# Where waits stand in a two-layer diffusion trunk, and attention denominators summed every second round

## The chip, the cores and the metric

The kernel runs on the 8 cores of one Trainium2 chip. Every core runs the same program on its own data: one latent sample of 4096 tokens and four prompts of 256 tokens. The metric is the device time of the slowest core in microseconds (us). Five engines work side by side, each in its own order: TensorE (PE, with its weight loads PEld), VectorE (DVE), ScalarE (ACT), GpSimd (POOL) and SyncE (SP), which issues most of the transfers. Semaphores alone order one engine against another.

## The reference, cut to what matters

```python
def rmsnorm(x, g): return x * rsqrt(mean(x * x) + EPS) * g

def trunk(x, cond, ...):                       # DEPTH = 2, D_MODEL = 1024
    for l in range(DEPTH):
        shift, scale, gate = split(silu(cond) @ w_ada[l] + b_ada[l], 3)
        h = rmsnorm(x, norm_pre[l]) * (1 + scale) + shift
        out = mixer_ap(h, ...) if l % 2 == 0 else mixer_c(h, ...)
        x = x + gate * rmsnorm(out, norm_post[l])

def mixer_ap(h, ...):                          # layer 0
    q_lat, kv_lat, k_pe, gate_a, pool_in, gate_b = split(h @ w_in)
    q_nope, q_pe = (rmsnorm(q_lat, q_norm) @ w_uq)   # 4 heads of 128 + 64
    ckv = rmsnorm(kv_lat, kv_norm)             # 128 wide, plus 256 cached keys for latents
    s = q_nope . k_nope + rope(q_pe) . rope(k_pe)
    o_a = softmax(s * scale) @ v               # latents: 4096 + 256 keys; prompts: their own 256
    o_b = multiscale_pool(pool_in, w_pool, pool_scale)   # windows 2, 4, 8, 16
    return concat(o_a * silu(gate_a), o_b * silu(gate_b)) @ w_out

def mixer_c(h, ...):                           # layer 1, chunks of 128 positions
    u, v, gate = split(h @ w_in, 3)            # 1024 -> 3 x 1024
    v = layernorm(gelu(v), ln_g, ln_b)
    sv = einsum(w_s, v) + b_s                  # 128 x 128 position mixing, 4 groups
    return (gelu(u) * sv * silu(gate)) @ w_out
```

## The kernel before

Matmuls are in bf16. Each core holds 10 blocks of 512 tokens: eight latent blocks (NBL) and two of prompts. Each engine's order is written out by hand (`sync_program`, `tensor_program` and so on). PE writes into PSUM groups ps_A, ps_B, ps_C of 1024 columns and ps_D; a group is given out again when the engine that reads it has raised its semaphore.

**Beginning.** The first layer's shift, scale and gate need 16 rows of `w_ada` ("ada rows", tiles `adas`), each multiplied and summed on DVE with two broadcast vectors that PE makes in ps_A and ps_B: two products per row, lines L1335 and L1339, counted in `s_ada`. POOL issues the input weights `W_in` in two parts: 448 columns for `stage` (L1860, after five rows) and those for the gates (L1864, after ten). SP issues, right behind the ada rows, the inputs of two weight products that are folded once (`uqT` to `piT`, L514 to L521), then the next tokens. PE does `stage` (L721), `gates` (L731), the folds (L694, L803).

**First pass** runs block by block: projection, norms, pooling sums on POOL, the pooling branch (`mix_b` on DVE, L1384 and L1387). Queries, gates and the pooling branch go to DRAM scratch.

**Attention** has 32 latent units (a query block of 512 and one head group) and eight prompt units behind latent units 1, 5, 9, and so on. The program lists steps of 256 keys; a round is two steps, and a unit has nine rounds, the last a single step. In round r PE does the scores of round r+1 (L835), their rotary part (L845, 64 rows), the denominators of round r-1 (L911, `sb_ones`, four column tiles of 32), side work, and the values of round r (L897). ACT writes exps (L1101) into six buffers `P`. When a unit ends, DVE copies the values (`o_copy`, L1507), splits the denominators into two bf16 halves (`den_split`, L1515, L1517), PE sums them (`den_sum`, L861, L862), DVE copies the sum (L1525), takes the reciprocal (L1529), normalises (L1532); PE applies the value weights (`value_out`, L871) and DVE the gate (`o_gate`, L1545). The tables `split_at`, `sum_at`, `value_at` (L425 on) say in which round each stands: for prompts three and six rounds behind the end. Between units DVE takes the second layer's 32 ada rows (tiles `adar`, `ada_at`), later a table of the gating unit (PE L879, DVE L1589) and eight gate rows (diagonal L1571, PE `row_product` L886).

**Passage.** Between first pass and attention DVE waits for stores of the first pass and, ahead of its round loop, for `sb_crow` (the conditioning vector, loaded back from scratch by SP).

**Third pass**, block by block, from the output projection on: `out_one` (L966; the mixed branches in MX), the residual row (`x1_rows`, DVE L1626, L1630), its norm (`x1_norm`, L1637, tile TB), transposes (`turn_x1`, L982), the modulated `sb_h` (`even_fill2` on DVE, L1646, `odd_fill2` on ACT), then u (L1003, L993), v (L1019), gate (`gate_c`), `spatial` (L1035), `out_two` (L1047). In block b, PE does `out_one` of block b+1 between the v groups. DVE does `v_stats`, `v_norm` (L1667), `gate_us` (L1677, L1681), `mix_c` (L1689, L1695). All the inverse roots of norms stand in one order on POOL (`root_one`: 0 for the output's norm, 1 for x1's; `v_root` for the layer norm; L1771, L1773).

Three lines per table say where a unit's end is worked off:

```python
sum_at[r + 2 if d["seq"] is None else r + 3] = d      # seq is None: a latent unit
value_at[r + 5 if d["seq"] is None else r + 6] = d
ada_at[round_of[step_of[(a // 2 + 1, 10 + 4 * (a % 2))]]] = a
```

## Time and profile before

| what | value |
|---|---|
| runs | 2106.9, 2111.76, 2111.84 us (median 2111.76) |
| profiled execution | 2108.49 us, its span 2106.9 us (core 6, the slowest; cores 2096.5 to 2106.9) |
| busy PE / PEld / DVE / ACT / POOL | 91% / 38% / 54% / 48% / 16% of the span |
| mean granted TensorE clock, by core | 0.968 to 0.971 |
| chain that ended last | PE 64%, DVE 15%, issue 8%, POOL 6%, DMA 3% |

Times run from the start of the span of one profiled execution. A granted clock of 1.0 is 2.4 GHz; the trace takes only the levels 1.0 and 0.5 (1.2 GHz), so a mean of 0.97 over a stretch is time at the lower level. In a row of a timeline "[13.34 <-DMA ...]" is the idle time of that engine before the row and what ended it; "x16" is a run of 16 like instructions, whose time is from the first start to the last end.

### The profile page before, as it was taken

How to read it: one execution, taken by the hardware profiler on the slowest of the kernel's cores; microseconds unless marked ns; L12 is line 12 of the kernel's file. 1: busy time of each engine (PE TensorE's matmuls, PEld its weight loads, DVE VectorE, ACT ScalarE, POOL GpSimd, SP SyncE). 2: the span in 40 equal slices, each digit the busy share in tenths (PEclk: the TensorE clock that was granted, in tenths of full speed). 3: DMA queues.
4: the chain of work that ended last, by engine and by line, in shares of the span. 5: the costliest groups of instructions: out<-in, count | busy, mean ns of one | idle time of the engine just before them, and what ended most of it. 6: DMA issues, size and time to landing. Idle time of an engine off the chain costs nothing.

```text
span 2106.9 us, 31605 instructions; the slowest of 8 cores (2096.5 to 2106.9 us)
## 1 busy us (share of the span) xinstructions
PE 1907.4 (91%) x10353; PEld 799.4 (38%) x10353; DVE 1146.2 (54%) x1508; ACT 1020.9 (48%) x1350; POOL 343.8 (16%) x570
## 2 busy tenths in 40 slices
PE   1699999949999999999999997999999999999996
PEld 0444554413333333323333333444444444444442
DVE  7246667325555555443434344656756756756656
ACT  1365655526666666656666663333423423323321
POOL 1034644520000000000000001211211211211211
PEclk9899999979999999999999998999999999999998
DMA  9645453342544243201010012020220320320211
GB/s 254 170 128 142 140 158 98 89 130 63 124 89 102 67 98 96 58 16 38 6 38 9 6 49 83 21 80 26 95 80 21 101 80 21 100 81 21 80 41 40
DMA packets 61857, 165.32 MB, mean 78 GB/s; under 512 B 8450, under 2 KB 25986, under 8 KB 61442
## 3 DMA queue, kind: packets, MB, share of 16 engines
q1 hardware_dynamic: 56546, 149.41, 23.1%
q0 software_dynamic: 5152, 13.90, 4.3%
q8 instruction: 89, 1.46, 0.3%
q14 instruction: 68, 0.56, 0.1%
q10 hardware_dynamic: 2, 0.01, 0.0%
HBM read 131.82 MB, written 45.36 MB: 84 GB/s over the span
## 4 chain that ended last, share of the span: by engine, by line
PE 64%; DVE 15%; issue 8%; POOL 6%; DMA 3%; SPq 1%; ACT 1%; DVEq 1%; POOLq 0%; ACTq 0%
PE ps_D L897 11%; PE ps_A L731 5%; PE ps_B L731 5%; PE ps_D L911 4%; PE ps_A L835 3%; PE ps_B L835 3%; PE ps_C L835 3%; POOL sb_rt L1773 3%; PE ps_D L721 3%; PE ps_A L1047 2%; DVE sb_tmp L1626 2%; DVE sb_sg L1677 2%; PE ps_A L845 2%; PE ps_B L845 2%; PE ps_C L1047 2%
## 5 line engine op out<-in xcount | busy, mean ns | idle before, releaser
L897 PE MATMUL ps_D<-sb_P,sb_KR 128*128 128x512 bf16 x1104 | 292.1, 384 | 31.0 <-DVE sb_osb L1507 31.0
L1101 ACT ACTIVATE sb_P<-ps_A 128x1024 bf16<-128x1024 f32 x186 | 189.9, 1021 | 139.3 <-PE ps_A L845 137.5
L1101 ACT ACTIVATE sb_P<-ps_B 128x1024 bf16<-128x1024 f32 x185 | 188.9, 1021 | 96.5 <-PE ps_B L845 91.7
L1101 ACT ACTIVATE sb_P<-ps_C 128x1024 bf16<-128x1024 f32 x181 | 184.8, 1021 | 82.3 <-PE ps_C L845 80.0
L1771 POOL TENSOR_SCALAR sb_rt<-sb_ms 128x1 f32<-128x1 f32 x120 | 38.4, 320 | 884.0 <-ACT sb_sq L1102 815.5
L897 PEld LDWEIGHTS ps_D<-sb_P,sb_KR 128*128 128x128 bf16 x1104 | 90.7, 98 | 161.3 <-issue 92.0
L1529 DVE RECIPROCAL sb_rc<-sb_rc 128x512 f32<-128x512 f32 x40 | 134.1, 3353 | 6.7 <-DVE sb_rc L1525 6.5
L731 PE MATMUL ps_A<-sb_hT,sb_W_in 128*128 128x512 bf16 x480 | 110.8, 385 | 13.8 <-DMA sb_W_in<-w_in_g 13.3
L835 PE MATMUL ps_A<-sb_QA,sb_KT 128*128 128x512 bf16 x372 | 111.9, 383 | 10.3 <-DVE sb_mixA L1545 5.1
L911 PE MATMUL ps_D<-sb_P,sb_ones 128*32 128x512 bf16 x1104 | 118.2, 390 | 0.2 <-DVE sb_den_lo L1517 0.2
L835 PE MATMUL ps_B<-sb_QA,sb_KT 128*128 128x512 bf16 x370 | 110.6, 380 | 8.1 <-DVE sb_mixA L1545 7.0
L1507 DVE COPY sb_osb<-ps_D 128x512 f32<-128x512 f32 x40 | 27.6, 690 | 165.6 <-PE ps_D L897 143.2
L835 PE MATMUL ps_C<-sb_QA,sb_KT 128*128 128x512 bf16 x362 | 108.1, 380 | 7.2 <-DVE sb_rc L1525 5.1
L731 PE MATMUL ps_B<-sb_hT,sb_W_in 128*128 128x512 bf16 x480 | 108.5, 379 | 0.0
L1773 POOL TENSOR_TENSOR sb_rt<-sb_rt,sb_mhalf 128x1 f32<-128x1 f32 x160 | 102.6, 641 | 23.7
L1689 DVE SCALAR_TENSOR_TENSOR sb_svt<-ps_D,sb_lngc,sb_R 128x512 f32<-128x512 f32 x80 | 59.7, 747 | 58.9 <-PE ps_D L1035 58.9
L1102 ACT ACTIVATE sb_sq3x<-sb_Y 128x1024 bf16<-128x1024 f32 x40 | 42.3, 1057 | 95.9 <-DVE sb_Y L1630 95.9
L993 PE MATMUL ps_C<-sb_h,sb_Wi 128*128 128x512 bf16 x384 | 86.8, 379 | 1.2 <-DVE sb_tmp L1626 1.2
L993 PE MATMUL ps_A<-sb_h,sb_Wi 128*128 128x512 bf16 x368 | 83.2, 379 | 1.0 <-DVE sb_tmp L1626 1.0
L993 PE MATMUL ps_B<-sb_h,sb_Wi 128*128 128x512 bf16 x368 | 83.2, 379 | 0.6 <-DVE sb_tmp L1626 0.6
L911 PEld LDWEIGHTS ps_D<-sb_P,sb_ones 128*32 128x32 bf16 x1104 | 30.2, 93 | 118.3 <-issue 118.3
L731 PEld LDWEIGHTS ps_A<-sb_hT,sb_W_in 128*128 128x128 bf16 x480 | 47.0, 99 | 69.7 <-issue 17.5
(249 smaller groups left out, 3288.7 us busy)
## 6 DMA issues: line engine op xcount, KB each, us to landing
sb_X<-xs SPq DMA_DIRECT2D x32, 512.0 KB, 9.4
sb_adar<-w_adaT SPq DMA_DIRECT2D x32, 512.0 KB, 4.0
sb_Y<-xs SPq DMA_DIRECT2D x32, 512.0 KB, 5.3
ys<-sb_Y SPq DMA_DIRECT2D x32, 512.0 KB, 3.5
sb_adas<-w_adaT SPq DMA_DIRECT2D x16, 512.0 KB, 13.0
sb_Wi<-w_inc POOLq DMA_DIRECT2D x8, 768.0 KB, 8.9
sg_d<-sb_sgA SPq DMA_DIRECT2D x10, 512.0 KB, 5.4
qa_d<-sb_qab SPq DMA_DIRECT2D x10, 512.0 KB, 2.7
```

Of the source, the lines that this page charges most:

```text
L721: ins = pe.matmul(Db[:, o0:o0 + 448], hT[b % 2][:, k, t * 128:(t + 1) * 128], W_in[:, k, 0:448], start=(k == 0), stop=(k == 7))
L731: ins = pe.matmul(bank[:, cc * 512:(cc + 1) * 512], W_in[:, k, w0_:w0_ + 128], hT[b % 2][:, k, :], start=(k == 0), stop=(k == 7))
L835: pe.matmul(S[:, half * 512:(half + 1) * 512], KT[:, 2 * d["pair"] + half, :], qa, start=True, stop=False)
L845: ins = pe.matmul(S[:, half * 512:(half + 1) * 512], KP[half * 64:(half + 1) * 64, d["pair"], :], QP[d["qs"]][half * 64:(half + 1) * 64, h ...
L897: ins = pe.matmul(Db[:, 0:512], KR[:, 2 * d["pair"] + half, :], pb[:, half * 512:(half + 1) * 512], start=(d["i"] == 0 and half == 0), sto ...
L911: ins = pe.matmul(Db[32 * j:32 * j + 32, 512:1024], ones32[:], P[m % 6][:, half * 512:(half + 1) * 512], start=(d["i"] <= 1), stop=fin, ti ...
L993: ins = pe.matmul(GRP[g][:, cc * 512:(cc + 1) * 512], Wi[:, k, w0_:w0_ + 128], h2[:, k, :], start=(k == 0), stop=(k == 7))
L1047: ins = pe.matmul(GRP[g][:, nb * 512:(nb + 1) * 512], us[:, k, t * 128:(t + 1) * 128], Wc[:, k, nb * 512:(nb + 1) * 512], start=(k == 0), ...
L1101: return act.activation(out=out, in_=in_, func=func, scale=scale, bias=bias)
L1529: v.reciprocal(out=rc[:], in_=rc[:]).then_inc(s_rc, 1)
L1689: v.scalar_tensor_tensor(out=svt[j % 2][:].rearrange("p (t n) -> p t n", t=4), in0=Db[:, (j % 2) * 512:(j % 2) * 512 + 512].rearrange("p ( ...
L1773: g.tensor_tensor(out=out, in0=out, in1=mhalf[:, 0:width], op=ALU.pow).then_inc(done, 1)
```

## The change

It alters the order of five engines and no arithmetic. In the beginning the first products of three ada rows need the first broadcast alone, POOL issues the gates' weights after eight rows, and SP issues the fold inputs only when these weights have landed. At the passage DVE's waits for stores and for `crow` move to before the first second-layer ada product, and the last pooling mix behind the first unit's split. Prompts are summed six rounds behind their end and valued nine, the copy of the sum goes ahead of the next split, and second-layer ada rows come one unit later. Denominators are collected and summed for two rounds at a time. In the third pass block 1's output projection moves ahead of block 0's transposes, with a buffer of its own (`MX1`, in the space of `us`, loaded in the last rounds), and the orders of DVE, ACT and POOL within a block change.

```diff
-            sum_at[r + 2 if d["seq"] is None else r + 3] = d
-            value_at[r + 5 if d["seq"] is None else r + 6] = d
+            sum_at[r + 2 if d["seq"] is None else r + 6] = d
+            value_at[r + 5 if d["seq"] is None else r + 9] = d
-            ada_at[round_of[step_of[(a // 2 + 1, 10 + 4 * (a % 2))]]] = a
+            ada_at[round_of[step_of[(a // 2 + 2, 10 + 4 * (a % 2))]]] = a
...
             sp.dma_start(out=rk[0][:], in_=rk_d[0]).then_inc(s_rk[0], 16)
+            sp.wait_ge(s_wg, 64)
             sp.dma_start(out=uqT[:], in_=w_uqT).then_inc(s_fold, 16)
...
             load_q(NBL, 2, 1)
-            load_q(1, 1, 1)
             sp.wait_ge(s_cst_d, 16)
...
             for a in range(3):
                 load_ada(a)
+            load_q(1, 1, 1)
...
+                    sp.wait_ge(s_V, units[("p", 7)]["end"] + 1)
+                    sp.dma_start(out=MX1[:, 4:8, :], in_=mb_d[1]).then_inc(s_lt, 16)
+                    sp.dma_start(out=MX1[:, 0:4, :], in_=ma_d[1]).then_inc(s_lt, 16)
...
                 if r >= 1:
-                    denominators(rounds[r - 1])
+                    pending.append(rounds[r - 1])
+                    d = steps[rounds[r - 1][-1]]
+                    if len(pending) == 2 or d["i"] == d["n"] - 1:
+                        for members in pending:
+                            denominators(members)
+                        pending = []
...
             out_one(0, 3)
+            for t in range(4):
+                out_one(1, t)
             turn_x1(0)
...
                     v_rows(b, t)
-                    if t >= 1 and more:
+                    if t >= 1 and more and b >= 1:
                         out_one(b + 1, t - 1)
...
-            v.wait_ge(s_fq, 2)
+            v.wait_ge(s_fq, 1)
...
+            for a in range(3):
+                v.wait_ge(s_as[a], 16)
+                gemv_one(a, 0)
+            v.wait_ge(s_fq, 2)
             for a in range(16):
-                v.wait_ge(s_as[a % 8], 16 * (a // 8 + 1))
-                gemv(a, adas[a % 8], (AB[0][:], AB[1][:]), junk1, 0, 8 * (a % 2) + a // 2, s_ada)
+                if a >= 3:
+                    v.wait_ge(s_as[a % 8], 16 * (a // 8 + 1))
+                    gemv_one(a, 0)
+                gemv_one(a, 1)
...
             mix_b(NB - 2)
-            mix_b(NB - 1)
-            v.wait_ge(s_om, 16 * NB)
+            v.wait_ge(s_xq, 4 * NB)
+            v.wait_ge(s_sq, NB)
             v.wait_ge(s_nk, 64)
-            v.wait_ge(s_oa, 16 * NB)
-            for i in range(2):
-                v.wait_ge(s_op[i], 16 * 5)
-            v.wait_ge(s_kte, NB)
...
-            v.wait_ge(s_lc, 16)
+            first_end = round_of[by_end[0]["end"]]
             for r in range(NR):
-                if r in split_at:
+                if r in sum_at and r in split_at:
+                    rc_copy(sum_at[r], side_group[("sum", r)])
                     den_split(split_at[r])
-                if r in sum_at:
-                    o_norm(sum_at[r], side_group[("sum", r)])
+                    o_norm(sum_at[r])
...
+                if r == first_end + 1:
+                    mix_b(NB - 1)
+                if r in ada_at and ada_at[r] == 0:
+                    v.wait_ge(s_lc, 16)
+                    v.wait_ge(s_oa, 16 * NB)
...
                 v_stats(b, 0)
+                v_stats(b, 1)
                 v_norm(b, 0)
-                v_stats(b, 1)
                 v_norm(b, 1)
...
-                gate_us(b, 3)
                 if more:
                     even_fill2(b + 1, 0)
+                gate_sg(b, 3)
+                if more:
                     even_fill2(b + 1, 2)
+                gate_u(b, 3)
...
             root_x(0)
-            g.wait_ge(s_ada, 10)
+            g.wait_ge(s_ada, 8)
...
                 v_root(b, 0)
                 v_root(b, 1)
-                if more:
+                if rows:
                     root_one(0, m, s_wq3, s_wr)
+                    root_one(1, m, s_x1q, s_x1r)
                 v_root(b, 2)
-                if more:
-                    root_one(1, m, s_x1q, s_x1r)
+                if rows:
                     root_one(0, m + 1, s_wq3, s_wr)
+                    root_one(1, m + 1, s_x1q, s_x1r)
                 v_root(b, 3)
-                if more:
-                    root_one(1, m + 1, s_x1q, s_x1r)
+                if rows:
                     root_one(0, m + 2, s_wq3, s_wr)
```

`gate_us` is cut into `gate_sg` (its first operation) and `gate_u`; `rc_copy` is the first operation of `o_norm`, now a function; `gemv_one` is one of the two products of `gemv`. What is left out are the second layer's squares on ACT and the preamble of the third pass on DVE and POOL, which follow block 1's move, and a prompt load moved by two rounds.

**PE, two full rounds of attention, before** (the two rotary pairs L845 of one round, then its denominators L911, values L897 and the scores L835 of the next):

```order
L845 MATMUL ps_B<-sb_QP_144,sb_KP 128x512 x2
L845 MATMUL ps_C<-sb_QP_144,sb_KP 128x512 x2
L911 MATMUL ps_D<-sb_P_165,sb_ones_46 32x512 x2
L911 MATMUL ps_D<-sb_P_166,sb_ones_46 32x512 x2
L897 MATMUL ps_D<-sb_P_167,sb_KR 128x512 x2
L897 MATMUL ps_D<-sb_P_168,sb_KR 128x512 x2
L835 MATMUL ps_A<-sb_QA_143,sb_KT 128x512 x2
L835 MATMUL ps_B<-sb_QA_143,sb_KT 128x512 x2
```

The same place now (L850 rotary, L902 values, L840 scores, L916 denominators):

```order
L850 MATMUL ps_B<-sb_QP_144,sb_KP 128x512 x2
L902 MATMUL ps_D<-sb_P_167,sb_KR 128x512 x2
L902 MATMUL ps_D<-sb_P_168,sb_KR 128x512 x2
L840 MATMUL ps_C<-sb_QA_143,sb_KT 128x512 x2
L840 MATMUL ps_A<-sb_QA_143,sb_KT 128x512 x2
L850 MATMUL ps_C<-sb_QP_144,sb_KP 128x512 x2
L850 MATMUL ps_A<-sb_QP_144,sb_KP 128x512 x2
L916 MATMUL ps_D<-sb_P_165,sb_ones_46 32x512 x2
L916 MATMUL ps_D<-sb_P_166,sb_ones_46 32x512 x2
L916 MATMUL ps_D<-sb_P_167,sb_ones_46 32x512 x2
L916 MATMUL ps_D<-sb_P_168,sb_ones_46 32x512 x2
L902 MATMUL ps_D<-sb_P_163,sb_KR 128x512 x2
```

One round goes from rotary to values with no denominators between, and the next sums four pairs of probabilities in a row.

**DVE at the first prompt unit, before** (rows 64 wide are the prompt's split; `sb_on_154` and `sb_mixA_158` are the prompt's, the others latent unit 1's):

```order
L1507 COPY sb_osb_152<-ps_D 128x512
L1515 CAST sb_den_hi<-ps_D 64x512
L1517 TENSOR_TENSOR sb_den_lo<-ps_D,sb_den_hi 64x512
L1525 COPY sb_rc<-ps_A 128x512
L1529 RECIPROCAL sb_rc<-sb_rc 128x512
L1532 TENSOR_TENSOR sb_on_155<-sb_osb_153,sb_rc 128x512
L1525 COPY sb_rc<-ps_A 128x512
L1529 RECIPROCAL sb_rc<-sb_rc 128x512
L1532 TENSOR_TENSOR sb_on_154<-sb_osb_152,sb_rc 128x512
L1545 TENSOR_TENSOR sb_mixA_157<-ps_B,sb_SG_162 128x512
L1545 TENSOR_TENSOR sb_mixA_158<-ps_B,sb_SG_148 128x512
```

And now (L1563 copy, L1553 and L1555 split, L1586 gate, L1359 and L1363 ada products):

```order
L1563 COPY sb_rc<-ps_A 128x512
L1553 CAST sb_den_hi<-ps_D 64x512
L1555 TENSOR_TENSOR sb_den_lo<-ps_D,sb_den_hi 64x512
L1570 RECIPROCAL sb_rc<-sb_rc 128x512
L1573 TENSOR_TENSOR sb_on_155<-sb_osb_153,sb_rc 128x512
L1586 TENSOR_TENSOR sb_mixA_157<-ps_B,sb_SG_162 128x512
L1563 COPY sb_rc<-ps_B 128x512
L1570 RECIPROCAL sb_rc<-sb_rc 128x512
L1573 TENSOR_TENSOR sb_on_154<-sb_osb_152,sb_rc 128x512
L1359 SCALAR_TENSOR_TENSOR sb_junk_138,sb_modc<-sb_adar_134,sb_crow 128x1024
L1363 SCALAR_TENSOR_TENSOR sb_junk_139,sb_modc<-sb_adar_134,sb_crow 128x1024
```

The latent unit's copy stands ahead of the split, its gate ahead of the prompt's reciprocal; two more ada products follow the rows shown, and only then the prompt's gate.

**DVE at the end of a third-pass block, before** (`sb_sg`, `sb_us`: the last gate; `sb_h`: the fill for the next block's first u group):

```order
L1677 SCALAR_TENSOR_TENSOR sb_sg<-sb_th_183,ps_A 128x1024
L1681 TENSOR_TENSOR sb_us<-sb_sg,sb_uT 128x1024
L1646 TENSOR_SCALAR sb_h_176<-ps_B,sb_Gc,sb_modc 128x512 x2
L1646 TENSOR_SCALAR sb_h_176<-ps_C,sb_Gc,sb_modc 128x512 x2
L1689 SCALAR_TENSOR_TENSOR sb_svt_188<-ps_D,sb_lngc,sb_R 128x512
```

And now:

```order
L1700 TENSOR_SCALAR sb_h_176<-ps_B,sb_Gc,sb_modc 128x512 x2
L1729 SCALAR_TENSOR_TENSOR sb_sg<-sb_th_184,ps_A 128x1024
L1700 TENSOR_SCALAR sb_h_176<-ps_C,sb_Gc,sb_modc 128x512 x2
L1738 TENSOR_TENSOR sb_us<-sb_sg,sb_uT 128x1024
L1746 SCALAR_TENSOR_TENSOR sb_svt_189<-ps_D,sb_lngc,sb_R 128x512
```

The first half of the fill stands ahead of the last gate, the second ahead of that gate's product.

## Rows read from the trace of the kernel before

**Rows 1.** Stages: window, length, busy PE, PEld, DVE, ACT, POOL, clock, DMA, GB/s.

```profile
480.00:1268.00 788.00, 763.18 (x4364) 255.57 (x4363) 373.12 (x458) 512.83 (x528) 8.63 (x16) 1.00 0.24 57
...
1367.00:2009.00 642.00, 603.44 (x3073) 282.74 (x3072) 413.93 (x513) 225.71 (x320) 123.48 (x256) 0.97 0.20 65
```

**Rows 2.** PE's waits by releaser: us in total, times, longest.

```profile
PE ps_D L897 <- DVE sb_osb L1507: 31.0, 1, 31.0
...
PE ps_B L982 <- DVE sb_TB L1637: 11.6, 1, 11.6
...
PE ps_A L1003 <- DVE sb_h L1646: 10.2, 3, 3.4
...
PE ps_B L835 <- DVE sb_mixA L1545: 7.0, 4, 1.9
```

**Rows 3.** Timeline of PE, beginning: start, length, operation, [idle before].

```profile
77.79 5.94 PE L731 MATMUL ps_A<-sb_hT,sb_W_in 128*128 128x512 bf16 x16 [13.34 <-DMA sb_W_in<-w_in_g]
83.57 3.62 PE L731 MATMUL ps_B<-sb_hT,sb_W_in 128*128 128x512 bf16 x16
```

**Rows 4.** Timelines of DVE, SP, POOL, beginning; last row: tile `sb_W_in`.

```profile
14.47 1.22 DVE L1335 SCALAR_TENSOR_TENSOR sb_junk<-sb_adas,ps_A 128x1024 bf16<-128x1024 f32 x1 [14.47 <-PE ps_B L684]
...
19.87 13.36 SPq L495 DMA_DIRECT2D sb_adas<-w_adaT  x8
...
37.95 3.25 POOL L1864 DMA_DIRECT2D sb_W_in<-w_in_g  x4 [8.97 <-DVE sb_junk L1339]
...
DMA to landing us min/median/max: 16.5/23.2/37.1
```

**Rows 5.** Timelines of PE and DVE, passage.

```profile
470.43 1.87 PE L897 MATMUL ps_D<-sb_P,sb_KR 128*128 128x512 bf16 x4 [31.03 <-DVE sb_osb L1507]
...
441.39 0.69 DVE L1384 SCALAR_TENSOR_TENSOR sb_pd<-sb_PA,sb_Ub 128x512 f32<-128x512 f32 x1 [14.55 <-POOL sb_ktmp L1856]
...
469.48 0.69 DVE L1507 COPY sb_osb<-ps_D 128x512 f32<-128x512 f32 x1 [22.41 <-DMA sb_crow<-sc_d]
```

**Rows 6.** Timeline of PE, first prompt and the gating unit's table.

```profile
602.16 0.59 PE L835 MATMUL ps_C<-sb_QA,sb_KT 128*128 128x512 bf16 x2 [1.02 <-DVE sb_rc L1525]
...
612.86 0.59 PE L835 MATMUL ps_A<-sb_QA,sb_KT 128*128 128x512 bf16 x2 [1.69 <-DVE sb_mixA L1545]
...
928.87 1.89 PE L879 MATMUL ps_C<-sb_wsF,sb_onesF 128*128 128x512 f32 x2 [2.04 <-DMA sb_wsF<-w_sT]
```

**Rows 7.** Timeline of PE, one full round; the page's group of exps.

```profile
1001.48 0.59 PE L835 MATMUL ps_B<-sb_QA,sb_KT 128*128 128x512 bf16 x2
...
1002.44 0.39 PE L845 MATMUL ps_B<-sb_QP,sb_KP 64*128 64x512 bf16 x2
1002.67 0.38 PE L845 MATMUL ps_A<-sb_QP,sb_KP 64*128 64x512 bf16 x2
1002.98 0.40 PE L911 MATMUL ps_D<-sb_P,sb_ones 128*32 128x512 bf16 x4
1003.31 1.04 PE L897 MATMUL ps_D<-sb_P,sb_KR 128*128 128x512 bf16 x4
1004.18 0.59 PE L835 MATMUL ps_C<-sb_QA,sb_KT 128*128 128x512 bf16 x2
...
L1101 ACT ACTIVATE sb_P<-ps_A 128x1024 bf16<-128x1024 f32 x186 | 189.9, 1021 | 139.3 <-PE ps_A L845 137.5
```

**Rows 8.** Timelines of POOL and DVE, a steady third-pass block.

```profile
1586.68 0.22 POOL L1771 TENSOR_SCALAR sb_rt<-sb_ms 128x1 f32<-128x1 f32 x1
...
1588.10 0.22 POOL L1771 TENSOR_SCALAR sb_rt<-sb_ms 128x1 f32<-128x1 f32 x1
...
1589.21 1.28 DVE L1626 SCALAR_TENSOR_TENSOR sb_tmp<-ps_B,sb_rt,sb_gP 128x1024 f32<-128x1024 f32 x1 [1.62 <-POOL sb_rt L1773]
...
1605.43 1.22 DVE L1677 SCALAR_TENSOR_TENSOR sb_sg<-sb_th,ps_A 128x1024 bf16<-128x1024 f32 x1
...
1607.43 0.99 DVE L1646 TENSOR_SCALAR sb_h<-ps_B,sb_Gc,sb_modc 128x512 bf16<-128x512 bf16 x2
```

More of the change, by code:

```diff
@@ L1309, in scalar_program @@
                 gate_tanh(b, 0)
-                if more:
+                if rows:
                     x1_square(m + 3)
@@ L1713, in vector_program @@
                     x1_norm(0, t - 1)
+            x1_rows(1, 0)
             x1_norm(0, 3)
+            x1_rows(1, 1)
+            x1_rows(1, 2)
             even_fill2(0, 0)
+            x1_rows(1, 3)
             even_fill2(0, 2)
+            for t in range(4):
+                x1_norm(1, t)
             for b in range(NB):
                 more = b + 1 < NB
+                rows = more and b >= 1
                 v_stats(b, 0)
+                v_stats(b, 1)
                 v_norm(b, 0)
-                v_stats(b, 1)
                 v_norm(b, 1)
-                if more:
+                if rows:
                     x1_rows(b + 1, 0)
@@ L1908, in gpsimd_program @@
                 root_one(1, t - 1, s_x1q, s_x1r)
+            root_one(0, 4, s_wq3, s_wr)
             root_one(1, 3, s_x1q, s_x1r)
+            root_one(0, 5, s_wq3, s_wr)
+            root_one(0, 6, s_wq3, s_wr)
+            root_one(1, 4, s_x1q, s_x1r)
+            root_one(0, 7, s_wq3, s_wr)
+            for n in range(5, 8):
+                root_one(1, n, s_x1q, s_x1r)
             for b in range(NB):
-                more = b + 1 < NB
+                rows = 1 <= b and b + 1 < NB
                 m = 4 * b + 4
```

91 lines of the change are left out of this document (65 added, 26 removed).

## The prediction

> **What bounds the kernel now.** I read the table by stages first. In attention (480 to 1268 us) PE is busy 763.18 of 788.00, in eight blocks of the third pass 603.44 of 642.00 [rows 1]: PE is the bound nearly everywhere, so only what stops PE, or makes its work shorter, can count. PE's waits by releaser are read next [rows 2]: 31.0 once on DVE's copy of the first attention sums, 11.6 once on a normalised tile at the head of the third pass, and the wait on `sb_h` at each third-pass block (10.2 for three of nine); the timeline adds 13.34 once on the input weights [rows 3]. DVE, ACT and POOL have room, but each runs its queue in order, so what counts is where a step stands in it. A stopped PE pays twice: after 13.34 of waiting the granted clock is at its lower level (1.2 instead of 2.4 GHz) and the first group of 16 matmuls takes 5.94 instead of 3.62 [rows 3].
>
> The profiled execution took 2108.49, the median of the runs is 2111.76, 3.3 (0.15%) above it. I sum against 2108.5 and add the 3.3 at the end. A difference of 0.3% (about 6 us) is what a measurement of this kernel can tell from no change.
>
> **Beginning.** POOL issues the gates' weights at 37.95, after the tenth ada row on DVE; the slowest piece of that tensor takes 37.1 to land and PE gets it at 77.79 [rows 3, 4]. Now the issue waits for eight rows: two rows of two products of 1.22 each, 4.9 earlier, at about 33.1. And SP holds the fold inputs (3.5 MB, `piT` alone 2 MB) until these weights are there, so they no longer share the queues. With the median 23.2 to landing and 3.25 of issuing [rows 4] the last piece is there at about 60; PE is ready at 77.79 - 13.34 = 64.45. The wait goes, and 2.3 of slow clock with it: 15.6. If landing still took 37.1: there at 73, 8.5 of the wait left, gain 5. What is late next: the fold inputs, which SP now issues from 60 on and which PE wants at about 78 (four groups of 3.5 after 64.45); `piT` is issued last, at about 68, and 2 MB more have to land. I see a few us of margin and take **-15** (-5 to -16). The first products of three ada rows may start before the second broadcast: at most 3 x 1.22 = 3.7 of DVE's chain from 14.47 on. But the last eight rows are issued from 19.87 at 1.67 each [rows 4], so DVE would only wait there; between 0 and 3.7 I take 0.5, inside the term.
>
> **Passage into attention.** DVE finished the ninth block's pooling mix near 427, then did the last one (from 441.39, eight operations of 0.69, 5.6) and then stood 22.41 before a wait for stores and for `sb_crow` until 469.48; PE stood 31.03 behind its copy, and its first values took 1.87 instead of 1.04 [rows 5, 7]. With the clock's tail (about 1.3 more) that is 33.5. Now these waits stand before the first product that reads `crow`, some 15 rounds of 2.70 (40 us) later, when SP's load has landed: free there. The last mix stands behind the first unit's split, so the copy `rc` that gives PE its score group back comes after it, near 447.7. PE reaches that need about 4 us after 439.4, so a stall of 4.3 and up to 1.7 of slow clock stay. **-27.5** (-26 to -29; if the mix cost nothing, -33).
>
> **Prompts.** Eight prompt units each cost PE 1.02 (its `rc` copy stands behind a split) and about 1.75 (the gate behind a second reciprocal; four such waits are 7.0) [rows 2, 6]: 8 x 2.77 = 22.2, with some 0.13 of issue beside each of the 16, 24.3. Sums now come six rounds behind the end and the copy ahead of the split: these go. New: ada products are one unit later, and after units 2, 6, 10, 14 a prompt's gate stands behind four products (4.8); by the order PE needs its group back about one round (2.8) into them: 1.8 x 4 = 7.2 back. At two prompts a diagonal stands behind the normalising: 1.45 x 2 = 2.9 back. At the fifth the table of the gating unit, 2.04 late in the trace [rows 6] with its tail, loses about 1.6 of 4.2. -24.3 + 7.2 + 2.9 - 1.6 = **-15.8** (-11, if every prompt's gate stalls somewhere, to -20).
>
> **Denominators.** A full round runs scores, rotary, denominators, values. Two rotary pairs, four column tiles and the values follow at 0.23, 0.31, 0.33 and 0.87 [rows 7]; the work itself is 0.22 for a set of tiles of one shape, so rotary to denominators has 0.09 over, denominators to values 0.11, values to scores none (4 x 0.217 = 0.87). Each of PE's tile shapes that follows another costs about 0.1. Taken two rounds at a time, 4 x 32 = 128 full rounds go from rotary straight to values: one change of shape less. Between 0.07 and 0.11 I take 0.10, nearest the two rows: **-12.8** (-9 to -14). Probabilities stay in their buffers one round longer, so every second exp (1.02) starts about 0.5 later; two of them fill 2.04 of the 2.70 of a round [rows 7], which leaves 0.66, so I charge nothing.
>
> **Head of the third pass.** PE waits 11.6 for the tile of block 0 [rows 2]. Now block 1's four output groups (3.62 each, overlapping a little, 14) stand in that wait and leave block 0's rounds. Their rows on DVE delay block 0's first group by about 5, but the block behind has 14 less to do, and 2 to 3 new stalls of 1 to 3: **-12** (-9 to -13). The loads for it come 64 deep in SP's queue before the pass ends, which PE reaches tens of us later.
>
> **Third pass, eight blocks.** 642.00 holds 38.6 of idle PE, and a granted clock of 0.97 loses some 19 more [rows 1]. The wait that ends last in a block is `sb_h` (3.4). It hangs on this chain: POOL's root for row m+2 starts at 1588.10, behind that of another row at 1586.68; DVE's row starts at 1589.21 after 1.62 of waiting for it; later DVE's gate (1605.43, then its product) stands 2.0 ahead of the fill at 1607.43 [rows 8]. The change puts the other root in POOL's idle time ahead of the layer-norm root, twice per block: 1.42 each, of which 2.3 get through (1.4 to 2.8). The fill of one half goes ahead of the last gate, the other ahead of its product: 1.5 of the 2.0 (0.6 to 2.0). So 3.8 per block, and with PE hardly stopping 1.5 of its 2.4 slow clock: 5.3 x 8 = **-42** (-30 to -48), and 1 at the last block.
>
> **Sum**: -15 - 27.5 - 15.8 - 12.8 - 12 - 42 - 1 = -126. 2108.5 - 126 = 1982.4; with 3.3 the median is about **1985**. The terms' bounds, taken as independent (root of the squares), give 1977 to 2002; all better ends together give 1971.
>
> **Rivals.** (1) *POOL's order moves nothing*: the layer-norm root is itself late, and row m+2 starts when it did; only the fill's 1.5 stays, 12 instead of 42. For: POOL has idle time there, so its input may be what is late. Against: the 1.42 between the two roots is plain. 2015. Chance 0.13.
>
> (2) *The batch loses what it saves*: eight denominator matmuls in a row, the second four onto column tiles in use, or exps that come 0.5 late, each cost. Price: 0.1 to 0.45 per pair, 13 to 57, against the 13 saved: 1998 to 2042, middle 2015. Against: four values in a row hide their weight loads entirely (0.87). Chance 0.12. The Trainium skill, in "TensorE: Matmul & The Clock Gate", Part 3 on row and column tiling, says that a weight load overlaps running matmuls only where its row group differs; column tiles share their rows, so by that rule the second four loads would stand open. The values' 0.87, all on the same rows, speaks against reading it so strictly [rows 7]; by the rule this term would be near zero or a loss, 2000 or more.
>
> (3) *The weights do not come sooner*: what holds the landing is not the fold inputs, and 8.5 of the 13.34 stays; or PE then waits for `piT`. 1995. For: the first of the pieces took 16.5, the slowest 37.1 [rows 4], while DVE ran without a break. Chance 0.10. The Trainium skill, "SBUF — State Buffer", the trap that DVE blocks DMA, says that descriptors of POOL's queue starve while DVE runs certain copies; by that rule these weights would wait for DVE's chain to end. No row here shows which of the two it was.
>
> (4) *Slower*: the exps become the chain of attention. They fill 2.04 of 2.70; if a batch that reads four buffers late makes PE wait for one whole exp (1.02) per pair, 128 x 1.02 = 131 comes back and eats all of the gain; above 1.0 per pair the kernel is slower than before. 2115 to 2125. Against: six buffers, 0.66 of room per round. Chance 0.02.
>
> (5) *Not what it says*: the new prompt order only moves its stalls (-4 instead of -15.8): 1997. Chance 0.08.
>
> **How the numbers follow.** The forecast has 0.55, its own range 1977 to 2002. The rivals (1), (2), (3), (5) end between 1995 and 2042, and two of them together near 2025. The range 1970 to 2020 reaches from the better ends to them and holds the forecast, (3), (5), (1) and half of (2). Faster by over 0.3% is everything but (4) and half a point of mishaps that add up: 0.965; within 0.3%: 0.015; slower: 0.02.
>
> **What would show it.** Right: no PE wait on the input weights; one wait of about 4 in place of 31.0; rounds that alternate between no denominators and eight matmuls of them, a pair 0.1 shorter; PE's wait on `sb_h` at most 1.5 per block and blocks 75 apart instead of 80.25; the first third-pass group some 5 later behind the fill, but the second block 12 earlier. Wrong: a PE wait on a fold input near 80, waits on exps in the rounds with eight denominators, `sb_h` waits above 3, or a row m+2 that still starts 1.6 after its root.

## The result, and the profile after

The changed kernel took 2033.32 us (median; 2016.95 to 2036.43) against 2109.62 of the kernel before on the same chip, ratio 0.9619, 95% interval 0.957 to 0.9668. In all of these runs but that of 2016.95 a pair of neighbouring cores, once two pairs, ended some 18 us or more behind the others, at a mean clock of 0.97 instead of 0.98; in the one that was traced they ran 162 us at a granted clock of 0.81. On two other chips the changed kernel took 2017.27 (ratio 0.9557, 0.9535 to 0.9578) and 2018.68 (0.9566, 0.9551 to 0.958). So the change gives about 92 where 126 had been forecast, and 16 of the first measurement come with such pairs. Some executions, of the kernel before too, ran up to 300 us longer with all the cores of a die, or of both, at a lower mean clock (down to 0.81), and are left out of every ratio. The stretch at 0.81 stands below in the windows behind the passage, first core 6, then core 2 of the same execution (length, busy PE, PEld, DVE, ACT, POOL, clock, DMA share, GB/s):

```profile
437.00:600.00 163.00, 160.22 (x795) 48.87 (x807) 76.92 (x93) 95.31 (x98) 3.84 (x7) 0.81 0.48 112
...
437.00:600.00 163.00, 159.47 (x936) 51.76 (x935) 87.24 (x105) 109.38 (x114) 4.38 (x8) 0.99 0.53 123
```

In the same 163 us, core 6 recorded 795 matmuls and core 2 936: both are busy all the time, but core 6's work is slower. Readings from this execution below are from core 2, which did not show it, or from core 6 long before it.

Where the time went, by first matmuls of a stage, mean over the eight cores (before, and the changed kernel measured again):

| stage | before | changed | difference | forecast |
|---|---|---|---|---|
| up to attention's first scores | 408.7 | 393.6 | -15.1 | -15 |
| attention, to the first output group | 857.5 | 807.2 | -50.3 | -56.1 |
| head of the third pass, to the second block | 98.0 | 86.9 | -11.1 | -12 |
| eight blocks | 641.9 | 629.4 | -12.5 | -42 |
| rest | 97.0 | 95.8 | -1.2 | -1 |
| span | 2103.1 | 2012.9 | -90.2 | -126 |

One stage alone is far off. PE's waits by releaser in the changed kernel, core 2 (in total, times, longest):

```profile
PE ps_C L1017 <- DVE sb_sg L1729: 7.9, 3, 2.6
...
PE ps_C L840 <- DVE sb_rc L1563: 6.3, 1, 6.3
...
PE ps_A L840 <- DVE sb_mixA L1586: 3.7, 2, 1.8
...
PE ps_B L840 <- DVE sb_R L1630: 2.5, 1, 2.5
...
PE ps_C L891 <- DVE sb_dg L1612: 1.5, 1, 1.5
```

Against [rows 2], the 31.0 on the values' copy and the 11.6 are gone; 6.3 on `rc` stand in place of the first. The wait ahead of the first u group (L1017) is still there, 2.6 instead of 3.4, and it has another releaser: no longer the fill `sb_h` but the last gate, `sb_sg`. Over the eight blocks PE is idle 31.0 instead of 38.6, and busy 598.71 instead of 603.44 for the same matmuls (core 2, against [rows 1]):

```profile
1286.65:1916.40 629.75, 598.71 (x3072) 281.45 (x3073) 415.50 (x513) 226.97 (x321) 136.98 (x256) 0.98 0.20 66
```

The wait on the input weights [rows 3] is gone too; gates start right behind the projection (timeline of PE, core 6):

```profile
59.73 2.25 PE L726 MATMUL ps_D<-sb_W_in,sb_hT 128*128 128x448 bf16 x11
62.03 3.40 PE L736 MATMUL ps_A<-sb_hT,sb_W_in 128*128 128x512 bf16 x15
```

Two rounds of attention, core 2, against [rows 7]:

```profile
905.23 0.38 PE L850 MATMUL ps_C<-sb_QP,sb_KP 64*128 64x512 bf16 x2
905.54 0.62 PE L916 MATMUL ps_D<-sb_P,sb_ones 128*32 128x512 bf16 x8
906.08 1.04 PE L902 MATMUL ps_D<-sb_P,sb_KR 128*128 128x512 bf16 x4
...
908.14 0.38 PE L850 MATMUL ps_A<-sb_QP,sb_KP 64*128 64x512 bf16 x2
908.46 1.04 PE L902 MATMUL ps_D<-sb_P,sb_KR 128*128 128x512 bf16 x4
```

Eight denominators take 0.54 before the values start, against twice 0.33: the second four add 0.21, the bare work. Rotary to values without any takes 0.32. A pair of rounds goes from 2 x (0.31 + 0.33) = 1.28 to 0.31 + 0.54 + 0.32 = 1.17.

And the end of a steady third-pass block, core 2: POOL's three roots, DVE's row m+2, its last gate and second fill, PE's gate group and first u group, against [rows 8]:

```profile
1578.18 0.77 POOL L1840 TENSOR_SCALAR sb_rt<-sb_ms 128x1 f32<-128x1 f32 x1 [4.37 <-ACT sb_sq3x L1118]
...
1579.75 0.22 POOL L1840 TENSOR_SCALAR sb_rt<-sb_bag 128x1 f32<-128x1 f32 x1
...
1580.78 0.22 POOL L1840 TENSOR_SCALAR sb_rt<-sb_ms 128x1 f32<-128x1 f32 x1
...
1582.55 1.28 DVE L1680 SCALAR_TENSOR_TENSOR sb_tmp<-ps_C,sb_rt,sb_gP 128x1024 f32<-128x1024 f32 x1 [0.21 <-POOL sb_rt L1842]
...
1599.84 1.21 DVE L1729 SCALAR_TENSOR_TENSOR sb_sg<-sb_th,ps_B 128x1024 bf16<-128x1024 f32 x1
1600.96 0.99 DVE L1700 TENSOR_SCALAR sb_h<-ps_A,sb_Gc,sb_modc 128x512 bf16<-128x512 bf16 x2
...
1580.26 3.62 PE L1007 MATMUL ps_B<-sb_h,sb_Wi 128*128 128x512 bf16 x16
...
1601.30 4.87 PE L1017 MATMUL ps_B<-sb_h,sb_Wi 128*128 128x512 bf16 x14 [2.63 <-DVE sb_sg L1729]
```

The same place before: PE's first gate group and first u group, ACT's square that the x1 root needs, POOL's layer-norm root (core 6):

```profile
1586.74 3.62 PE L993 MATMUL ps_A<-sb_h,sb_Wi 128*128 128x512 bf16 x16
1608.56 4.72 PE L1003 MATMUL ps_A<-sb_h,sb_Wi 128*128 128x512 bf16 x14 [3.39 <-DVE sb_h L1646]
...
1584.76 0.19 ACT L1102 ACTIVATION_READ_ACCUMULATOR sb_sq3x<-sb_Y 128x1 f32 x1
...
1585.26 0.22 POOL L1771 TENSOR_SCALAR sb_rt<-sb_bag 128x1 f32<-128x1 f32 x1 [4.52 <-DVE sb_bag L1659]
```

Before, PE's first gate group started at 1586.74 and row m+2 at 1589.21 [rows 8], 2.47 behind it; now it starts 1582.55 - 1580.26 = 2.29 behind it. The row came 0.2 earlier, not 2.3. Its wait of 1.62 fell to 0.21, but only since x1's norm of row m+1, which stood behind the row, now stands in that time. From the row to the first u group it was 1608.56 - 1589.21 = 19.35 and is 1601.30 - 1582.55 = 18.75: 0.6 shorter, not 1.5.

### The profile page after: what moved, and what is told of

The parts are those of the page before. It is cut to its first block, busy times and chain, and to the rows that moved or that the text cites. A ratio compares the mean times of both kernels' runs of the same rounds, so it can differ in the third digit from the quotient of the medians.

```text
span 2031.2 us, 31420 instructions; the slowest of 8 cores (2008.1 to 2031.2 us)
## 1 busy us (share of the span) xinstructions
PE 1886.3 (93%) x10166; PEld 788.2 (39%) x10353; DVE 1147.0 (56%) x1508; ACT 1021.6 (50%) x1350; POOL 360.1 (18%) x570
## 4 chain that ended last, share of the span: by engine, by line
PE 72%; DVE 11%; issue 7%; POOL 6%; ACT 2%; DMA 1%; DVEq 0%; POOLq 0%; ACTq 0%; SPq 0%
PE ps_D L902 12%; PE ps_A L736 5%; PE ps_B L736 5%; PE ps_D L916 4%; PE ps_C L840 4%; PE ps_B L840 4%; PE ps_A L840 4%; PE ps_D L726 3%; POOL sb_rt L1842 3%; PE ps_A L1061 2%; PE ps_C L850 2%; PE ps_A L850 2%; PE ps_B L850 2%; PE ps_B L1061 2%; PE ps_C L1061 2%
## 5 line engine op out<-in xcount | busy, mean ns | idle before, releaser
L902 PE MATMUL ps_D<-sb_P,sb_KR 128*128 128x512 bf16 x1062 | 291.3, 393 | 7.0 <-issue 6.3
L1840 POOL TENSOR_SCALAR sb_rt<-sb_ms 128x1 f32<-128x1 f32 x120 | 47.2, 393 | 921.2 <-ACT sb_sq L1118 800.0
L902 PEld LDWEIGHTS ps_D<-sb_P,sb_KR 128*128 128x128 bf16 x1104 | 91.7, 99 | 167.2 <-issue 112.8
L840 PE MATMUL ps_C<-sb_QA,sb_KT 128*128 128x512 bf16 x362 | 112.1, 390 | 5.8 <-DVE sb_rc L1563 4.6
L840 PE MATMUL ps_A<-sb_QA,sb_KT 128*128 128x512 bf16 x359 | 111.5, 391 | 5.7 <-DVE sb_mixA L1586 2.5
L840 PE MATMUL ps_B<-sb_QA,sb_KT 128*128 128x512 bf16 x356 | 110.0, 389 | 5.5 <-DVE sb_mixA L1586 2.6
L1842 POOL TENSOR_TENSOR sb_rt<-sb_rt,sb_mhalf 128x1 f32<-128x1 f32 x160 | 109.2, 682 | 23.7
L736 PE MATMUL ps_A<-sb_hT,sb_W_in 128*128 128x512 bf16 x469 | 106.1, 379 | 1.2 <-ACT sb_W_in L1117 0.7
L1545 DVE COPY sb_osb<-ps_D 128x512 f32<-128x512 f32 x40 | 27.5, 688 | 135.5 <-PE ps_D L902 135.5
L916 PE MATMUL ps_D<-sb_P,sb_ones 128*32 128x512 bf16 x1104 | 97.5, 396 | 0.0
L850 PE MATMUL ps_C<-sb_QP,sb_KP 64*128 64x512 bf16 x370 | 73.4, 393 | 0.6
L850 PE MATMUL ps_A<-sb_QP,sb_KP 64*128 64x512 bf16 x368 | 72.9, 393 | 0.4
```

The costliest lines, as they stand in the source:

```text
L736: ins = pe.matmul(bank[:, cc * 512:(cc + 1) * 512], W_in[:, k, w0_:w0_ + 128], hT[b % 2][:, k, :], start=(k == 0), stop=(k == 7))
L840: pe.matmul(S[:, half * 512:(half + 1) * 512], KT[:, 2 * d["pair"] + half, :], qa, start=True, stop=False)
L850: ins = pe.matmul(S[:, half * 512:(half + 1) * 512], KP[half * 64:(half + 1) * 64, d["pair"], :], QP[d["qs"]][half * 64:(half + 1) * 64, h ...
L902: ins = pe.matmul(Db[:, 0:512], KR[:, 2 * d["pair"] + half, :], pb[:, half * 512:(half + 1) * 512], start=(d["i"] == 0 and half == 0), sto ...
L916: ins = pe.matmul(Db[32 * j:32 * j + 32, 512:1024], ones32[:], P[m % 6][:, half * 512:(half + 1) * 512], start=(d["i"] <= 1), stop=fin, ti ...
L1842: g.tensor_tensor(out=out, in0=out, in1=mhalf[:, 0:width], op=ALU.pow).then_inc(done, 1)
```

## The experiments

Theory: in the third pass POOL's queue has three roots ahead of row m+2 in either order, and from that row to the last gate DVE works almost without a break (the longest, 0.53, is on the root of an x1 row), so the first u group waits for DVE's work, not for POOL's order. Rival: the order is worth what was forecast and something else took it back. The other runs undo one part of the change each.

**The order of a block put back** (`e_third_old`).

```diff
                 if rows:
+                    x1_rows(b + 1, 2)
                     x1_norm(b + 1, 1)
-                    x1_rows(b + 1, 2)
...
+                gate_sg(b, 3)
+                gate_u(b, 3)
                 if more:
                     even_fill2(b + 1, 0)
-                gate_sg(b, 3)
-                if more:
                     even_fill2(b + 1, 2)
-                gate_u(b, 3)
...
                     root_one(0, m, s_wq3, s_wr)
-                    root_one(1, m, s_x1q, s_x1r)
                 v_root(b, 2)
                 if rows:
+                    root_one(1, m, s_x1q, s_x1r)
                     root_one(0, m + 1, s_wq3, s_wr)
-                    root_one(1, m + 1, s_x1q, s_x1r)
                 v_root(b, 3)
                 if rows:
+                    root_one(1, m + 1, s_x1q, s_x1r)
                     root_one(0, m + 2, s_wq3, s_wr)
```

The first `v_norm` goes back ahead of the second `v_stats` as well.

> The changed kernel with the order of a steady third-pass block on DVE and POOL put back (the head of the third pass, block 1's early output projection, stays changed). Theory A: in POOL's order three roots stood ahead of row m+2 before and three stand there now, so the order was worth only the fill ahead of the last gate: blocks go from 78.7 back to about 80.3 apart, an undisturbed core from 2012 to 2024 (+9 to +15). Rival B: the order is worth the forecast 42 and another part of the change gives 30 back in the third pass: blocks go to 83 or more, +30 to +42.

2032.24 us (0.9614, 0.9574 to 0.9654). The eight blocks take 641.9 on the mean core, as before the change, against 629.4, and PE's wait is on the fill again (waits of PE, core 2):

```profile
PE ps_C L1017 <- DVE sb_h L1700: 11.3, 3, 3.8
```

The order alone is worth 12.5, and nothing in the third pass eats it: theory A.

**One root less ahead of a row** (`e_root0_first`): `root_one(0, m + 1)` ahead of `root_one(1, m)`.

> The changed kernel with only POOL's order in a block altered: the root for output row m+1 ahead of the x1 root of row m, so that one root less stands ahead of rows m+1 and, through DVE, of row m+2. Theory A (POOL's queue holds row m+2): row m+2 starts on DVE 2.0 to 2.6 earlier against the gate group than in the changed kernel (2.3 behind its start now), the wait before the first u group falls from 2.6 to under 1, blocks come 75.5 to 76.5 apart instead of 78.7, an undisturbed core at 1986 to 1994. Rival B (behind row m+2 DVE is bound to PE's gate groups anyway): the row may move but blocks stay at 78 to 79, time within 4 of 2012.

2009.38 us (0.9506, 0.9466 to 0.9545); the blocks take 619.4, 77.4 apart. The wait ahead of the u group did not fall below 1, it is 2.84, and POOL still has three roots in a row (POOL and DVE, core 2):

```profile
1652.19 0.77 POOL L1840 TENSOR_SCALAR sb_rt<-sb_ms 128x1 f32<-128x1 f32 x1 [3.34 <-ACT sb_sq3x L1118]
...
1653.76 0.22 POOL L1840 TENSOR_SCALAR sb_rt<-sb_bag 128x1 f32<-128x1 f32 x1
...
1654.78 0.22 POOL L1840 TENSOR_SCALAR sb_rt<-sb_ms 128x1 f32<-128x1 f32 x1
...
1656.56 1.28 DVE L1680 SCALAR_TENSOR_TENSOR sb_tmp<-ps_A,sb_rt,sb_gP 128x1024 f32<-128x1024 f32 x1 [0.21 <-POOL sb_rt L1842]
```

Neither theory holds: the row starts 1656.56 - 1655.13 = 1.43 behind the gate group instead of 2.29, not 2.0 to 2.6 earlier, and the blocks are 1.3 shorter, not the same (two small PE waits went, and the clock stayed up in some blocks). From row m+2 to the u group it is 18.97, no less than the change's 18.75. The next run shortens that stretch.

**Work taken out of DVE's stretch** (`e_defer_mix`).

```diff
                 gate_u(b, 1)
-                mix_c(b, 0)
+                mix_svt(b, 0)
...
-                mix_c(b, 1)
+                mix_svt(b, 1)
...
                 gate_u(b, 3)
+                mix_us(b, 0)
+                mix_us(b, 1)
```

> The changed kernel with the second operations of the first two mixes of a block moved on DVE from ahead of the last gate to behind it; nothing else. Theory A: between output row m+2 and the last gate DVE has work without a break (18.5), and the first u group waits for that gate, so 2 x 0.6 less ahead of it makes the wait 1.2 shorter (2.6 to 1.4), blocks come 77.0 to 77.5 apart instead of 78.7, the time falls by 9 to 14 (2002 to 2008 undisturbed). Rival B: PE waits elsewhere for what is moved (the mixes are the input of the last groups): blocks stay at 78.5 to 79.

The reading rests on one execution, 1990.13, with all cores between 1984.0 and 1988.5, so it has no interval; the other three, 2233.55 to 2282.59, are of the long kind left out above. The blocks take 605.3, 75.7 apart, 24 less than the change's. Only 0.9 of the wait went (PE, core 4):

```profile
1589.74 2.53 PE L1017 MATMUL ps_B<-sb_h,sb_Wi 128*128 128x512 bf16 x11 [1.76 <-DVE sb_sg L1729]
```

The rest, of the 3.0 per block, is the wait of 0.70 at the second transposes, which went too, and the clock: in the trace of the change each block had a stretch at the lower level, here six or seven of eight have none. The expectation named the right cause and missed the size by half, because it left the clock out.

**Both, and the layer-norm root first** (`e_chain`): the mixes moved, the x1 root behind the roots that a row waits for, row m+2 ahead of x1's norm of row m+1.

> The mixes moved as in the run with the mixes alone, and POOL's and DVE's order so that no x1 root stands ahead of the layer-norm root and the root of an output row, and row m+2 ahead of x1's norm of row m+1. Theory A: row m+2 starts 1.5 to 2.2 earlier, DVE's stretch is 1.2 shorter, the wait before the first u group falls from 2.6 to under 0.6 and blocks come 75.0 to 76.2 apart, the time falls by 22 to 32 to 1983-1994. Rival B: the row does not move because its input (ACT's square of the output group) is what is late: 77 to 77.5 apart, as with the mixes alone.

1980.06 us (0.9395, 0.9357 to 0.9433). The blocks take 590.7, 73.85 apart. PE's gate group, DVE's row m+2 and PE's first u group, core 2:

```profile
1569.34 3.62 PE L1007 MATMUL ps_B<-sb_h,sb_Wi 128*128 128x512 bf16 x16
...
1569.50 1.28 DVE L1680 SCALAR_TENSOR_TENSOR sb_tmp<-ps_C,sb_rt,sb_gP 128x1024 f32<-128x1024 f32 x1 [0.60 <-POOL sb_rt L1848]
...
1587.05 3.61 PE L1017 MATMUL ps_B<-sb_h,sb_Wi 128*128 128x512 bf16 x16 [1.05 <-DVE sb_sg L1729]
```

The row starts 0.16 behind the gate group instead of 2.29, and the u group 17.55 behind the row instead of 18.75. Windows over seven blocks, core 2: the change, then this run:

```profile
1363.80:1916.40 552.60, 525.43 (x2688) 246.68 (x2689) 363.83 (x449) 198.35 (x280) 119.77 (x224) 0.98 0.20 65
```

```profile
1365.50:1882.50 517.00, 509.60 (x2688) 244.11 (x2689) 361.11 (x449) 198.34 (x282) 121.33 (x224) 1.00 0.21 70
```

PE's idle time goes from 27.2 to 7.4 and its busy time, for the same 2688 matmuls, from 525.4 to 509.6, which is the clock: 35.6 in all, of which 16 are the clock's. Theory A, and more than expected, though the wait fell to 1.05, not under 0.6. The blocks are 14.6 shorter than with the mixes alone, so the order counts as well, once it moves the row.

**Denominators each round** (`e_each_round`): the pending list flushed every round.

> The changed kernel with the denominators summed in each round as before; all else stays. Theory A: batching saves 0.09 per pair of rounds, so an undisturbed core goes from 2012 to 2020-2026, and a pair of cores still shows a stretch at a granted clock of 0.81 in most runs, because that comes from going into attention without the pause of 31. Rival B: the stretch at 0.81 comes from the denser rounds: no core shows it in any run (all cores at 0.98 and within 10 of each other), and the slowest core is at 2020 to 2028, below the 2033 of the changed kernel. Rival C: batching saved nothing: 2008 to 2014 undisturbed.

2035.01 us (0.9628, 0.9587 to 0.9668); attention takes 822.8 instead of 807.2. Batching is worth 15.6, 0.12 per pair of rounds: theory A on the batch, a little more than expected (cores at 2028 on the mean, not 2020 to 2026). No pair of cores was behind here, against theory A's other half; that it comes with the denser rounds, as rival B has it, does not fit the kernel before, which showed such pairs too (below).

**The passage's waits put back** (`e_passage_wait`).

> The changed kernel with the waits of the passage put back (last pooling mix and the waits for stores and crow ahead of the first copy of attention); all else stays. Theory A: PE stands some 31 again, an undisturbed core goes from 2012 to 2034-2042, and no core of any run shows a stretch at a granted clock of 0.81, so the slowest core is at 2036 to 2046. Rival B: the stretch does not depend on the pause and stays in most runs: slowest core 2052 to 2060, with a pair of cores 18 longer than the others. Rival C: the pause was worth less than it looked, under +18 undisturbed.

2042.67 us (0.9664, 0.9631 to 0.9697); attention 833.1, so the passage is worth 25.9 (theory A); no pair of cores was behind. PE waits 33.5 again (waits of PE, core 2):

```profile
PE ps_D L902 <- DVE sb_osb L1549: 33.5, 1, 33.5
```

**Prompts as before** (`e_prompts_old`): `r + 3`, `r + 6`, and the split ahead of the copy; the second layer's ada rows stay one unit later.

> The changed kernel with the prompts' sums and values back at three and six rounds behind their end and the split ahead of the copy, the second-layer ada rows staying one unit later. Theory A: the waits of 1.0 and 1.7 at each of eight prompts come back (22), those on the gates behind ada products go (7), a few others change by 3: attention takes 11 to 16 longer than the 807 of the changed kernel, 2025 to 2033 in all. Rival B: the new order only traded waits for the same amount of others: within 5 of 2017.

Its five runs took 2032.31 to 2051.46, four of them with pairs of cores behind; in the traced one the pair stood at 0.81 near the end of the third pass, so attention can be read: 820.8 to 825.0 by core, 15.2 more than 807.2 on the mean. Theory A: the waits of 1.0 came back.

**The hold taken away** (`e_no_hold`): SP no longer waits ahead of the fold inputs.

> The changed kernel without SP's wait ahead of the fold inputs, so that they share the queues with the gates' weights again; the earlier issue by POOL stays. Theory A: the hold is what took most of PE's 13.3 away: PE waits 6 to 11 for the weights again and the time rises by 6 to 13 (2020 to 2030 undisturbed). Rival B: the issue two rows earlier was enough: PE waits under 3 and the time is within 4.

2029.23 us (0.9609, 0.9572 to 0.9646), 11.9 later on the mean core at the first scores; the wait on the weights is back in full (PE, core 1):

```profile
76.46 5.89 PE L735 MATMUL ps_A<-sb_hT,sb_W_in 128*128 128x512 bf16 x16 [14.23 <-DMA sb_W_in<-w_in_g]
```

So the hold does nearly all of it, more than theory A allowed: POOL's issue alone, at 30.39 in this trace instead of 37.95, brings the weights 1.3 earlier (76.46 instead of 77.79).

**The early products taken away** (`e_late_products`).

> The changed kernel with DVE's first ada product waiting for both broadcasts again. Theory A: the earlier start is what brought the first projection (54.7 on the mean core instead of 57.1): it starts 2 to 3.5 later and the time is 2019 to 2021. Rival B (as the prediction had it): DVE's chain is held by the landing of the ada rows, nothing moves: 2016 to 2018, the projection at 54 to 55.5.

Its five runs took 2037.25 to 2056.93, all with one to three pairs of cores behind, so the time decides nothing. In the trace the projection starts at 57.6 on the mean core instead of 54.7 (theory A), but the first scores only 1.1 later: the 2.9 are mostly lost again before attention. Cores 2, 3, 6 and 7, which showed no 0.81, ended at 2011.9 to 2014.6, where the change stands too (rival B).

**The change again** (`e_again`), unaltered.

> The changed kernel itself once more, on another chip than its first measurement. Theory A: the stretch of 162.5 at a granted clock of 0.81 on one pair of cores belongs to the chip and the moment, not to the change (the kernel before has shown cores at 0.957 too): 2012 to 2020 in nearly all runs, cores within 12 of each other. Rival B: the change calls it forth: again most runs at 2030 to 2036 with one pair of cores 18 longer at 0.970.

2017.27, 2016.2 to 2018.08: theory A there. But on yet another chip the kernel with the early products taken away had pairs behind in every run, and a kernel without the pause of 6.2 between first pass and attention (`e_copy_first`, below) had none, so four kernels were run side by side for it, with and without that pause (`rc_copy` ahead of the last pooling mix), with and without the third pass's chain.

```diff
-                if r == first_end + 1:
-                    mix_b(NB - 1)
...
                     rc_copy(sum_at[r], side_group[("sum", r)])
+                    if r == first_end + 2:
+                        mix_b(NB - 1)
                     o_norm(sum_at[r])
```

> The changed kernel, beside the three below on one chip. Theory A (the pause of 6.2 at the passage, followed by a short stretch of slow clock, calls forth the stretch of 161 at 0.81 that pairs of cores showed): a pair shows it in some runs here and in f_chain, and in none of the two kernels with the copy first. Rival B (it comes with the chip's own moment, whatever the kernel): it shows in all four kernels about equally often, or in none. Undisturbed time 2016 to 2018.

> The changed kernel with the copy of the first attention sum ahead of the last pooling mix; nothing else. Theory A: 2010 to 2013, no run with a pair of cores 18 longer. Rival B: such runs as often as in f_changed.

> The kernel with POOL's and DVE's chain in the third pass again (the pause of 6.2 stays). Theory A: 1978 to 1981 undisturbed, and runs with one pair of cores 18 to 20 longer as often as in f_changed. Rival B: as in the others.

> Both: chain and copy first again. Theory A: 1973 to 1976 in every run that is not in the whole-die slow state, cores within 12 of each other. Rival B: as in the others.

Runs with all cores together took 2015.28 to 2019.11, 2009.73 to 2013.04, 1978.59 to 1979.88, and 1973.43 and 1974.52. A pair of cores about 0.97 in its mean clock and some 30 behind the others of its run stands among the runs of `f_chain_copy` too (2003.03: cores 6 and 7 at 1998.7 and 2001.4), where the pause of 6.2 is gone; the same holds for `e_copy_ada` below (2037.34). The kernel before, with its pause of 31, showed such pairs as well (2124.72, cores 6 and 7 at 0.958 and 0.957). So theory A fell. Rival B holds in part: three of the four kernels show such pairs, `f_changed_copy` in none of its four runs. What calls them forth stays open.

**The best version** (`e_copy_first`): chain and copy first.

> The kernel of the run on POOL's and DVE's chain in the third pass (1980), with the copy of the first attention sum ahead of the last pooling mix instead of behind it; the reciprocal stays behind the mix. Theory A: PE's wait of 6.2 at the passage falls to under 1 and with it a stretch of slow clock, attention takes 6 to 9 less (797 to 801 instead of 806): 1971 to 1975. Rival B: the mix is late for its store and the first prompt's queries: PE waits for them, 1978 or more.

1973.98 us (0.9355, 0.932 to 0.939), attention 802.6 instead of 806.4: theory A in the time, short of it in attention. Not all of the 6.2 went; PE now waits 2.56 for the normalised values, behind the mix (PE, core 1):

```profile
435.26 0.59 PE L876 MATMUL ps_A<-sb_on,sb_W_uv 128*128 128x512 bf16 x1 [2.56 <-DVE sb_on L1573]
```

**And every second ada row later** (`e_copy_ada`).

> As the run with the copy first, and every second ada row three rounds... taken at the unit's last step instead of its eighth round, so that a prompt's gate stands ahead of it. Theory A: the four waits of 1.8 behind latent units 2, 6, 10, 14 go: attention 6 to 9 shorter than there. Rival B: the products then delay the copy of the unit's values that stands behind them, and PE waits for that at each of 16 units: no gain or a loss of up to 16.

1976.03 (0.9358, 0.9322 to 0.9393), no gain in the time; attention took 800.2, 2.4 less and not 6 to 9. The four waits of 1.8 on the prompts' gates became four of 1.5 on the values' copy, rival B's wait at fewer units than it had (PE, core 1):

```profile
474.43 1.02 PE L902 MATMUL ps_D<-sb_P,sb_KR 128*128 128x512 bf16 x4 [1.54 <-DVE sb_osb L1545]
```

## Why the prediction was wrong

The direction was right and four of the five stages came near; one term was far off, and the range did not hold the time: the third pass is 29.5 short and the cores at 0.81 cost 16, which is nearly all of the 48 between 1985 and 2033.

**The failed step** is the one on the third pass: "The change puts the other root in POOL's idle time ahead of the layer-norm root, twice per block: 1.42 each, of which 2.3 get through". The other root was not ready in that idle time. It needs ACT's square of the row before, and that ended at 1584.76 + 0.19 = 1584.95, 0.3 before POOL took up the layer-norm root, so nothing of it could go into the idle time ahead of that: POOL's idle time is 4.52 ahead of the layer-norm root before and 4.37 ahead of the x1 root now. So two roots changed places, and row m+2 still waits for three in a row, its own the last. The run `e_chain` shows that the step could be had the other way round: with the x1 root behind the roots that rows wait for, and the row ahead of x1's norm, the row came 2.1 earlier. Rival (1) said that the row would not move, at 12 for the stage; 12.5 were measured, and putting the order back gave the same 12.5. That its figure fits is luck in part, as its 1.5 for the fill was 0.6. The prediction gave it 0.13 although its own sentence for it (POOL has idle time there, so its input may be what is late) could have been checked in the trace: the row of the x1 root waits for nothing, being directly behind the layer-norm root, and so says nothing on when its input came; ACT's square does.

The second half of the step fell as well: "1.5 of the 2.0" were 0.6. The fill went ahead, and then the first u group waited for its PSUM group, which the last gate frees. The wait that took the place of the one removed stood one instruction further on the same engine. With 3.9 of waits per block left, the clock kept falling: of the 3.8 per block that waits were to give, PE's idle time gave about 0.9 (38.6 to 31.0 over eight blocks), and of the 1.5 for the clock its busy time gave 0.6 (603.4 to 598.7). That is 29.5 of the 36 that the spans are short.

**Beginning**: -15 forecast, -15.1 measured, by luck in part: the earlier issue, which the term counted 4.9 for, gave 1.3 alone, and the first products started the projection 2.9 earlier, where 0.5 had been taken. Of rival (3) the first half fell: without the hold the weights come nearly as late as before, so it was SP's transfers that held them up. Its second half came, small: PE waits 1.3 to 3.0 for `piT` on five cores of the change measured again, a sign that the prediction named as wrong. The Trainium skill, "SBUF — State Buffer", in "SBUF: two separate sides", says that a transfer issued by POOL cannot get its descriptors while DVE runs certain operations. That did not hold up the last piece here: before, the chain of products that rival (3) had in mind was done at 53.8, and PE got the weights at 77.79.

**Passage**: 27.5 forecast, 25.9 by undoing it; the wait of 4.3 that was to stay is 4.6 to 6.3 (the term's 33.5 adds up to 33.2 by its own rows). **Prompts**: the waits that were to go are gone, and those that were to come came, by name and size: 1.7 to 1.8 on four gates, 1.5 and 1.9 at two diagonals, 2.5 at the table; undone alone, with the ada rows left one unit later, the order is worth 15.2 against 15.8. **Denominators**: 12.8 (9 to 14) forecast, 15.6 by undoing, and rivals (2) and (4) fell. The Trainium skill, "TensorE: Matmul & The Clock Gate", Part 3, would have the second four weight loads wait for the first four matmuls on the same rows; they added 0.21, the bare streaming, so the measurement speaks against that reading. The three together gave 50.3, not the 56.7 of the single ones; that they share waits and slow clock may be why, but no run shows it. **Head**: 12 forecast, 11.1.

**The range** (1970 to 2020) holds 2017 and not 2033. It had no case for a third level of the clock, since no row of the kernel before showed one. No run ties these stretches to the change: the kernel before had pairs at a mean clock of 0.957 too, and the change ran without them on another chip.

## What to carry to other kernels

Before counting a queue move as a gain, look up when the moved instruction's own input ends: behind another instruction its wait is hidden, and the trace shows none. Where an engine works almost without a break from the late event to the wait, take work out of that stretch (two operations of 0.6 moved behind the wait gave 24 over eight blocks), and bring the event forward by what it really waits for (one root less ahead of another row gave 10; the layer-norm root first, on top of the 24, gave 14.6). And list all that a group waits for, its buffer too, since the second to last of them is the next wait.
